# Two 128-column weight tiles of a slot laid column by column in turn

## The edit

Of every 256 columns of a slot that holds stationary tiles, the two tiles of 128 are laid in turn: column 0 of the first, column 0 of the second, column 1 of the first, and so on. A weight load takes its 128 columns with a step of two elements. Slots or parts of slots that are moving operands stay as they were, with a step of one. The packing is done on the host; transfers and splits are unchanged in size and order.

```diff
             def w(g, c0, n=P):
-                return w_hi[:, g % NBUF, c0:c0 + n], w_lo[:, g % NBUF, c0:c0 + n]
+
+                if n == P:
+                    first = c0 - c0 % (2 * P) + c0 % (2 * P) // P
+                    c = slice(first, first + 2 * P - 1, 2)
+                else:
+                    c = slice(c0, c0 + n)
+                return w_hi[:, g % NBUF, c], w_lo[:, g % NBUF, c]
...
-def _slot(*parts):
-
-    flat = [np.concatenate(tiles, axis=2).reshape(P, -1) for tiles in parts]
+def _between(tiles):
+
+    t = np.concatenate(tiles, axis=2)
+    return t.reshape(P, t.shape[1], -1, 2, P).swapaxes(3, 4).reshape(t.shape)
+
+
+def _slot(stationary, moving=None):
+
+    flat = [_between(stationary).reshape(P, -1)] if stationary else []
+    if moving:
+        flat.append(np.concatenate(moving, axis=2).reshape(P, -1))
...
-        rows4(w_in, 512 * i, r(vb, 512))
+        rows4(w_in, 512 * i, r(vb, 512), True)
...
-        slots.append(w_down[256 * i:256 * i + 256].reshape(2, P, D).transpose(1, 0, 2).reshape(P, -1))
+        slots.append(_slot([_tile(w_down[256 * i:256 * i + 256], r(0, D))]))
```

More of the change, by code:

```diff
@@ L2746, in _stream, with rows4 @@
     pair(w_in, r(ka), r(va))
-    def rows4(w_, r0, cols):
-        slots.append(_slot([_tile(w_[r0:r0 + 4 * P], cols)]))
+    def rows4(w_, r0, cols, moving=False):
+        tile = [_tile(w_[r0:r0 + 4 * P], cols)]
+        slots.append(_slot(None, tile) if moving else _slot(tile))
     for i in range(2):
```

## The computation

```python
proj = jnp.einsum('bld,dc->blc', hn, w_in[layer])
h = h + rms_norm(jnp.einsum('blc,cd->bld', mix, w_out[layer]), ln_post_mix[layer])
gu = jnp.einsum('bld,df->blf', hn, w_gate_up[layer])
ff = jnp.einsum('blf,fd->bld', jax.nn.silu(gu[..., :D_FF]) * gu[..., D_FF:], w_down[layer])
...
proj = jnp.einsum("bsd,dp->bsp", u, w_in)
y_a = jnp.einsum("bsc,cd->bsd", a * jax.nn.silu(a_gate), w_a_out)
out = jnp.einsum("bsd,de->bse", m, w_o)
```

## Where the time went without the edit

| what | value |
|---|---|
| median of 3 runs | 1712.26 us |
| the profiled execution's span | 1708.3 us |
| TensorE matmul busy | 1687.0 us (99%) |
| TensorE weight load busy | 1401.2 us (82%) |
| VectorE, ScalarE busy | 1065.2 us (62%), 723.3 us (42%) |
| chain that ended last, by engine | PE 96%, DVE 2%, DMA 1%, ACT 1% |
| chain, lines 640, 642, 641 of `mm3` | 29%, 29%, 28% |
| granted TensorE clock, by stretch | 0.95 to 1.00 |

### One profiled run, no edit

How to read it: one execution, slowest core, us unless ns; L and a number is a source line. 1 busy time by engine, 2 the same in 40 slices (tenths; PEclk the granted TensorE clock), 3 DMA queues, 4 the chain that set the end, 5 groups by cost and what they waited for, 6 DMA issues and landing times.

```text
span 1708.3 us, 21445 instructions
## 1 busy us (share of the span) xinstructions
PE 1687.0 (99%) x8588; PEld 1401.2 (82%) x8588; DVE 1065.2 (62%) x1779; ACT 723.3 (42%) x1155; POOL 154.8 (9%) x144
## 2 busy tenths in 40 slices
PE   8999999999999999999999999999999999999997
PEld 8877777888888888888888888889888888888886
DVE  7355557766665347745769665657554769667565
ACT  5436664322222237476423222535566533332533
POOL 2100000000000000111100000011211100000012
PEclk9999999999999999999999999999999999999998
DMA  4331012555554321221222222221322122222221
GB/s 178 116 112 50 26 50 87 201 196 194 197 197 160 111 99 75 99 84 65 75 99 92 97 90 94 96 99 50 124 99 75 49 99 99 97 91 90 93 99 50
DMA packets 31138, 177.49 MB, mean 104 GB/s; under 512 B 3677, under 2 KB 5869, under 8 KB 13886
## 3 DMA queue, kind: packets, MB, share of 16 engines
q1 hardware_dynamic: 22048, 144.71, 23.6%
q0 software_dynamic: 8608, 31.21, 5.3%
q10 hardware_dynamic: 382, 0.19, 0.0%
HBM read 171.28 MB, written 4.78 MB: 103 GB/s over the span
## 4 chain that ended last, share of the span: by engine, by line
PE 96%; DVE 2%; DMA 1%; ACT 1%; issue 0%; ACTq 0%; DVEq 0%
PE ps L640 29%; PE ps L642 29%; PE ps L641 28%; PE ps L1264 1%; PE ps L1252 1%; PE ps L875 1%; PE ps L905 1%; PE ps L838 1%; DVE h L1905 1%; PE ps L1099 1%; PE ps L897 1%; PE ps L678 1%; PE ps L870 0%; PE ps L836 0%; DMA w_raw<-in_w 0%; PE ps L849 0%
## 5 line engine op out<-in xcount | busy, mean ns | idle before, releaser
L640 PE MATMUL ps<-Xh,w_hi 128*128 128x512 f32 (+2 forms) x1760 | 667.0, 379 | 4.7 <-DVE y L1905 2.1
L642 PE MATMUL ps<-Xh,w_lo 128*128 128x512 f32 (+2 forms) x1760 | 655.7, 373 | 0.0
L641 PE MATMUL ps<-Xl,w_hi 128*128 128x512 f32 (+2 forms) x1760 | 655.6, 373 | 0.0
L1905 DVE TENSOR_TENSOR w_lo<-w_raw,w_hi 128x2048 fp32r<-128x2048 f32 (+1 forms) x161 | 312.2, 1940 | 252.1 <-ACT w_hi L1344 251.8
L640 PEld LDWEIGHTS ps<-Xh,w_hi 128*128 128x128 f32 x1760 | 331.8, 189 | 68.9 <-issue 10.8
L1344 ACT ACTIVATE w_hi<-w_raw 128x2048 fp32r<-128x2048 f32 (+1 forms) x158 | 260.5, 1652 | 294.1 <-DMA w_raw<-in_w 271.2
L641 PEld LDWEIGHTS ps<-Xl,w_hi 128*128 128x128 f32 x1760 | 332.0, 189 | 59.1 <-issue 2.6
L642 PEld LDWEIGHTS ps<-Xh,w_lo 128*128 128x128 f32 x1760 | 331.6, 188 | 57.9
L1912 DVE SCALAR_TENSOR_TENSOR cacc<-ain,vec,cacc 128x512 f32<-128x512 f32 x240 | 166.4, 764 | 0.0
L1344 ACT ACTIVATE gt<-ps 128x512 f32<-128x512 f32 x48 | 28.6, 596 | 200.7 <-PE ps L642 200.6
L640 PE MATMUL ps<-act_h,w_hi 128*128 128x512 f32 (+1 forms) x192 | 71.5, 373 | 1.7 <-DVE act_l L1905 1.7
(11 more groups left out here) (322 smaller groups left out, 2165.1 us busy)
## 6 DMA issues: line engine op xcount, KB each, us to landing
w_raw<-in_w SPq DMA_DIRECT2D x134, 1024.0 KB, 4.8
ada_w<-in_w_ada POOLq DMA_DIRECT2D x48, 512.0 KB, 4.7
bias_scratch<-brow POOLq DMA_DIRECT2D x2, 1312.0 KB, 6.6
h<-in_xT SPq DMA_DIRECT2D x4, 512.0 KB, 5.9
out<-h SPq DMA_DIRECT2D x8, 256.0 KB, 2.1
bias<-bias_scratch POOLq DMA_DIRECT2D x1, 1024.0 KB, 9.3
bias<-bias_scratch POOLq DMA_DIRECT2D x1, 512.0 KB, 7.4
cact<-in_c POOLq DMA_DIRECT2D x1, 512.0 KB, 6.5
```

Of the source, the lines that this page charges most:

```text
L640: nc.tensor.matmul(o_, whi, xhi, start=start, stop=False)
L641: nc.tensor.matmul(o_, whi, xlo, start=False, stop=False)
L642: return nc.tensor.matmul(o_, wlo, xhi, start=False, stop=stop)
L1905: return nc.vector.tensor_tensor(o_, a_, b_, op)
```

## On the chip

Slower: a run takes 2.0% more time than it did.

The changed kernel takes 1743.53 us (median of 4 runs, 1740.95 to 1744.72) against 1710.91 us for the kernel before on the same chip (4 runs): a ratio, estimated from all these runs, of 1.0196, 95% interval 1.0179 to 1.0213 (the two medians alone give 1.0191). It is slower by about 33 us, just above the range that was given. The profiled execution's span is 1739.2 us, 30.9 us more than before.

The account below looks back on a forecast made before the run. The prediction took TensorE to bound the kernel through the pitch of streamed-weight matmuls. Removing 0 and adding 0 summed to 1,712 us; with a small loss weighted above a small gain it predicted 1,713 us, range 1,697 to 1,742.

Parts of the forecast that it names:

- TensorE bounds the kernel, and the pitch counts: Whole kernel: TensorE has 96% of the span, three streamed-weight matmul lines 86%, about 1,469 of 1,708 us; their pitch counts.
- Transfers and splits stay as they were: Whole kernel: every transfer, split, matmul and their order unchanged; only the weight load differs, reading every second element.
- The length of a load is hidden under the matmul, so removing 0 and adding 0 gives 1,712 us: 512-column matmuls: starts 0.23 us apart, load ends after 0.19 us, 0.03 us before the next start; sum 1,712 us.
- Weights of 8 columns have the same pitch as those of 128, so the 13 ns are not the load's: 264-column matmuls: pitch 0.13 us, still 0.12 with 8-column weights; about 13 ns over 512 columns' streaming time not the load's.
- Contention between load and moving operand could move the pitch, 15 us for each 1%: Streamed-weight matmuls: both read the same memory at once; each 1% on the pitch is 15 us, small loss likelier than gain.
- The strongest way to slower: a load takes twice as long, and the 576 short matmuls pay 69 us, 1,781 us: 256- and 264-column matmuls: doubled load takes them from 0.12 to about 0.24 us, 69 us, ending 1,781; one chance in ten.

## Afterwards

### Why the prediction was wrong

The kernel is slower by 33 us because its 512-column matmuls with streamed weights start 233.3 ns apart instead of 226.7; this distance from start to start is the pitch. The 5,760 of them take 31.8 us longer, against 30.9 us for the whole span; everything else adds up to -0.9. A pitch of 226.7 ns was seen only with contiguous weight loads whose addresses equal those of the moving operand modulo 256 bytes. A step of two elements keeps the start and changes the walk, and that pitch is lost.

- *TensorE bounds the kernel, and the pitch counts.* Right, by the sum just given.
- *Transfers and splits stay as they were.* Right: the split on VectorE takes 1940 ns in both.
- *The length of a load is hidden under the matmul, so removing 0 and adding 0 gives 1,712 us.* This step failed. The load is hidden still: it is recorded at 193 ns in a pitch of 233. But hidden in length is not without effect. While it runs the matmul reads its moving operand from the same memory, and the pitch depends on where the weights lie: with contiguous loads, moving w_lo and w_hi by 64 bytes gave 233.3 ns, by 128 bytes 232.5, while the one of the three buffers that was left at 0 in the same run kept 226.7. With the same offsets and a step of two the order turned: 233.0 at 0, 230.0 at 64, 231.5 at 128. So neither the step nor the offset has a price of its own; the pair has. The change's step of two at offset 0 costs 6.6 ns for each of these matmuls, where the prediction put 0.
- *Weights of 8 columns have the same pitch as those of 128, so the 13 ns are not the load's.* That was read from two neighbouring starts each at 264 columns. Over many starts the pitches are 121.3 ns with 128 columns of weights and 119.9 with 8, so the load costs little there, and the step of two little more: with the change those matmuls sum to 37.8 us instead of 37.4, and the 256-column ones to 87.4 instead of 87.5. It was carried over to 512 columns, where moving the weights by 64 bytes costs 6.6 ns. Why the short ones keep their pitch was not settled.
- *Contention between load and moving operand could move the pitch, 15 us for each 1%.* This comes nearest to what the runs show, but it was left outside the sum and given too small a size: the pitch rose by 2.9% (226.7 to 233.3 ns), the time of all 512-column matmuls by 2.4% (1355.4 / 1323.6), since the attention part of the first block, about 232 ns already, hardly changed, and some 3 us of waits fell away. That the two reads meet in the memory is argued from the offsets; no run shows it directly.
- *The strongest way to slower: a load takes twice as long, and the 576 short matmuls pay 69 us, 1,781 us.* Not with a step of two: 188 to 193 ns. With a step of four the like happens: 310 ns, the short matmuls pay 104.4 us and the 512-column ones, which were to stay hidden, 48.1, and the kernel takes 1869.18 us. The count was wrong too: the first two slots of each hybrid layer also move halves of 256 columns, so 960 matmuls are short, and the same price would have given 115 us.

The kernel before and its trace held the warning. The program has a function, `in_phase`, that places moving operands at the start of w_hi modulo 256 bytes. At 72 us the value slots move w_hi over activations whose rows are not in phase, but start 64, 128, 192 and 0 bytes further on in turn, in a long unbroken run:

```profile
71.76 0.40 PE L640 MATMUL ps<-w_hi,Xh 128*128 128x512 f32 x1
...
75.93 0.39 PE L640 MATMUL ps<-w_hi,Xh 128*128 128x512 f32 x1
```

18 matmuls in 4.17 us are 231.7 ns each, at the same width and full clock as the 226.7 ns of the value slots of the hybrid layers, whose rows are in phase. In the same slots weights of 16 columns, whose load is recorded at 94 ns, go with 231.0 ns, so the length of the load was not the reason. Two pitches for one form of matmul mean that something besides its length sets the pitch; asking what differed would have led to the addresses.

What stays open: what inside the memory would make the two reads meet was not measured. Moving the weights alone lost the 226.7 ns, and so did rows of activations out of phase with weights in place; whether moving both together keeps it, so that only the difference counts, was not run. Stepping w_lo's loads alone raised all three pitches (230.8, 230.0 and 232.5 ns), and with a step of two and six offsets from 0 to 160 bytes one buffer alternated between 233.2 and 230.4 ns at the same addresses. In the kernel before, a stream that starts at 254.6 us goes 236, 228, 232 and 231 ns from its second matmul on before it repeats 227, 227, 226. So the stream of loads and matmuls settles into patterns, which this study describes but does not explain.

### What to carry to other kernels

Read a stream's pitch from starts many matmuls apart, to a nanosecond, in each stage and for each buffer: on 5,760 matmuls 6.6 ns are some 2% of this kernel. Where loads and moving operands overlap, treat the weights' step and their offset against the moving operand as one setting, and measure it as a pair; different offsets for the buffers of a rotation measure three in one run. A step of four float32 elements in a weight load is to be avoided where 256 or 264 columns move (0.12 to 0.23 us of pitch); widths between 264 and 512 were not run.

### What the runs showed of the hardware

- A weight load's time and its effect on the pitch are two things. From a step of two to a step of four, 117 ns more of recorded load (193 to 310) cost 1.7 ns of pitch at 512 columns; 64 bytes of offset, with the recorded load unchanged at 188 ns, cost 6.6 ns.
- The page "SBUF — State Buffer" of the Trainium skill (section "Who interferes with whom") gives TensorE two independent read ports, one for the moving operand and one for the weight load. By that the weights' offset would not matter; with contiguous loads the runs show 226.7 ns at 0 against 233.3 at 64 bytes, and the measurement decides.
- The pitches are steady to the nanosecond: three matmuls take 680 ns in the kernel before (226.7 x 3) and 700 ns in the changed one (233.3 x 3), through whole stages.
